# Cross-attention scores as three fp32r products of two-part queries and keys

## The diff under test

The queries are scaled in place in PSUM. ScalarE rounds them into `q_hi` (both 128-row halves of a job with one copy that also reorders), VectorE writes the rest into `q_lo`, and only then is the job's pair of banks given back. The keys are split likewise, the rounded part on ScalarE ahead of the queries, the rest on VectorE behind the first job's scaling. Each score product becomes three fp32r products. `pT_lo` gets another order of its dimensions, since it shares its place with `q_lo`.

```diff
-        qT = at("qT", [P, DT, T], rS)
+        q_hi, q_lo = at("q_hi", [P, TT, DT, P], rS, F32R), at("q_lo", [P, TT, DT, P], rX + 16 * KB, F32R)
+        k1_hi, k1_lo = at("k1_hi", [P, DT, MEM], rY + 40 * KB, F32R), at("k1_lo", [P, DT, MEM], rK, F32R)
-        pT_lo = at("pT_lo", [P, MT, XH_, T], rX + 16 * KB, F32R)
+        pT_lo = at("pT_lo", [P, TT, MT, XH_, P], rX + 16 * KB, F32R)
...
+        q_scaled, q_rounded, Q0 = dtx, softplus, 2
...
                         for kk in range(2):
-                            last = nc.tensor.matmul(b[:, i * MEM:(i + 1) * MEM], qT[:, 2 * h + kk, m * P:(m + 1) * P],
-                                                    k1[:, 2 * h + kk, :], start=(kk == 0), stop=(kk == 1))
+                            for n, (qq, ww) in enumerate(((q_hi, k1_hi), (q_hi, k1_lo), (q_lo, k1_hi))):
+                                last = nc.tensor.matmul(b[:, i * MEM:(i + 1) * MEM], qq[:, m, 2 * h + kk, :], ww[:, 2 * h + kk, :],
+                                                        start=(kk == 0 and n == 0), stop=(kk == 1 and n == 2))
...
                 if step == 3:
-                    pe.wait_ge(q_ready, DT)
+                    pe.wait_ge(q_ready, 1 + 4)
...
             copy(v1_hi[:], v1[:]).then_inc(v1_split, 1)
+            copy(k1_hi[:], k1[:]).then_inc(q_rounded, 1)
+            for i in range(4):
+                j = JOBS["q1"] + i
+                act.wait_ge(q_scaled, Q0 + i + 1)
+                copy(q_hi[:, :, 2 * i:2 * i + 2, :].rearrange("p m k q -> p k m q"),
+                     g_bank[:, 2 * (j % 2):2 * (j % 2) + 2, :].rearrange("p k (m q) -> p k m q", m=TT)).then_inc(q_rounded, 1)
...
                 for f in range(2):
-                    ins = v.tensor_tensor(qT[:, 2 * i + f, :], g_bank[:, 2 * (j % 2) + f, :], rstd[:], ALU.mult)
-                    if f == 0:
-                        ins.then_inc(q_ready, 1)
-                    else:
-                        done(ins, q_ready, g_free[j % 2])
+                    g = g_bank[:, 2 * (j % 2) + f, :]
+                    ins = v.tensor_tensor(g, g, rstd[:], ALU.mult)
+                done(ins, q_scaled)
+                if i == 0:
+                    dve.wait_ge(q_rounded, Q0 + 1)
+                    v.tensor_tensor(k1_lo[:], k1[:], k1_hi[:].bitcast(F32), ALU.subtract).then_inc(q_ready, 1)
+                dve.wait_ge(q_rounded, Q0 + 1 + i + 1)
+                for f in range(2):
+                    k = 2 * i + f
+                    ins = v.tensor_tensor(q_lo[:, :, k, :], g_bank[:, 2 * (j % 2) + f, :].rearrange("p (m q) -> p m q", m=TT),
+                                          q_hi[:, :, k, :].bitcast(F32), ALU.subtract)
+                done(ins, q_ready, g_free[j % 2])
```

More of the change, by code:

```diff
@@ L1490, in _ @@
                             pe.wait_ge(v1_split, V1_SPLIT0 + 2 + MT * (TT - 1) + mm + 1)
-                        last = nc.tensor.matmul(b, vv[:, mm, i * P:(i + 1) * P], pp[:, mm, i // 2, :],
+                        last = nc.tensor.matmul(b, vv[:, mm, i * P:(i + 1) * P], pp[:, :, mm, i // 2, :] if q == 2 else pp[:, mm, i // 2, :],
                                                 start=(q == 0 and mm == 0), stop=(q == 2 and mm == 1))
@@ L3103, in p_rest @@
                     dve.wait_ge(pT_ready, MT * m + mm + 1)
-                    done(v.tensor_tensor(pT_lo[:, mm, :, m * P:(m + 1) * P], b, pT_hi[:, mm, :, m * P:(m + 1) * P].bitcast(F32),
+                    done(v.tensor_tensor(pT_lo[:, m, mm], b, pT_hi[:, mm, :, m * P:(m + 1) * P].bitcast(F32),
                                          ALU.subtract), v1_split, t_free[BANK[r]])
```

## The program it belongs to

```python
def memory_cross_attention(q_in, m_in, w_q, w_kv, w_o):
    q = (q_in @ w_q).reshape(bsz, s, XATTN_HEADS, XATTN_HEAD_DIM)      # 512 tokens, 4 heads of 256
    k, v = jnp.split(m_in @ w_kv, 2, axis=-1)                          # 256 memory rows
    ...
    scores = jnp.einsum("bshd,bmhd->bhsm", q.astype(jnp.float32), k.astype(jnp.float32))
    probs = jax.nn.softmax(scores * (XATTN_HEAD_DIM ** -0.5), axis=-1).astype(v.dtype)
    o = jnp.einsum("bhsm,bmhd->bshd", probs, v).reshape(bsz, s, D_MODEL)
    return o @ w_o
```

## Baseline

| what | value |
|---|---|
| median of 3 runs | 1640.48 us |
| profiled execution, its own time | 1641.67 us |
| its span | 1640.0 us |
| mean granted TensorE clock | 0.999 |
| PE busy | 1614.0 us (98%) |
| DVE busy | 1054.2 us (64%) |
| ACT busy | 665.4 us (41%) |
| POOL busy | 1050.4 us (64%) |
| chain of waits, PE's share | 86% |

### Its profile

How to read it: one execution, slowest core, us unless ns; L and a number is a source line. 1 busy time by engine, 2 the same in 40 slices (tenths; PEclk the granted TensorE clock), 3 DMA queues, 4 the chain that set the end, 5 groups by cost and what they waited for, 6 DMA issues and landing times.

```text
span 1640.0 us, 23143 instructions
## 1 busy us (share of the span) xinstructions
PE 1614.0 (98%) x8429; PEld 1365.1 (83%) x8429; DVE 1054.2 (64%) x1641; ACT 665.4 (41%) x1164; POOL 1050.4 (64%) x793
## 2 busy tenths in 40 slices
PE   6999999999999999999999999999999999999998
PEld 5887887888888989999988888886878878877887
DVE  5323948774647745735747997999646886556614
ACT  5421247421324623523544456665313245555301
POOL 7676674567657784784765888787468653334664
PEclk9999999999999999999999999999999999999999
DMA  6333333322343242342334333222243322111231
GB/s 213 111 123 104 128 103 105 102 91 90 102 154 103 78 138 68 104 131 76 102 104 129 86 94 103 78 78 78 79 153 100 91 74 78 52 52 52 78 122 58
DMA packets 183225, 162.56 MB, mean 99 GB/s; under 512 B 7636, under 2 KB 174160, under 8 KB 182608
## 3 DMA queue, kind: packets, MB, share of 16 engines
q1 hardware_dynamic: 182920, 161.10, 31.4%
q10 hardware_dynamic: 200, 0.06, 0.0%
HBM read 155.87 MB, written 4.23 MB: 98 GB/s over the span
## 4 chain that ended last, share of the span: by engine, by line
PE 86%; DVE 9%; ACT 2%; POOL 1%; issue 1%; DMA 1%; DVEq 0%; SPq 0%; ACTq 0%; POOLq 0%
PE g_bank L1092 49%; PE g_bank L1509 10%; PE g_bank L1116 5%; PE g_bank L1141 3%; DVE t_bank L3298 2%; PE g_bank L1572 2%; PE t_bank L1509 2%; PE t_bank L1856 2%; PE g_bank L1726 1%; PE t_bank L1868 1%; PE t_bank L1452 1%; PE t_bank L1845 1%; DVE acc L2872 1%; PE t_bank L1657 1%; PE g_bank L1282 1%
## 5 line engine op out<-in xcount | busy, mean ns | idle before, releaser
L858 POOL TENSOR_TENSOR w_lo<-w_raw,w_hi 128x512 fp32r<-128x512 f32 x264 | 369.6, 1432 | 5.5
L841 POOL TENSOR_SCALAR w_hi<-w_raw 128x2048 fp32r<-128x2048 f32 x67 | 133.5, 1992 | 362.5 <-PE g_bank L1092 150.4
L1092 PE MATMUL g_bank<-x_hi,w_hi 128*128 128x512 f32 (+1 forms) x912 | 362.8, 398 | 0.6 <-DVEq L2742 0.2
L1092 PE MATMUL g_bank<-x_hi,w_lo 128*128 128x512 f32 (+1 forms) x912 | 353.7, 388 | 0.0
L1092 PE MATMUL g_bank<-x_lo,w_hi 128*128 128x512 f32 (+1 forms) x912 | 353.5, 388 | 0.0
L1092 PEld LDWEIGHTS g_bank<-x_hi,w_hi 128*128 128x128 f32 x912 | 171.3, 188 | 38.3 <-issue 4.8
L1092 PEld LDWEIGHTS g_bank<-x_hi,w_lo 128*128 128x128 f32 x912 | 171.2, 188 | 34.8
L1092 PEld LDWEIGHTS g_bank<-x_lo,w_hi 128*128 128x128 f32 x912 | 171.4, 188 | 33.9 <-issue 1.4
L3298 DVE SCALAR_TENSOR_TENSOR t_bank<-hc,cols,t_bank 128x512 f32<-128x512 f32 x280 | 187.0, 750 | 4.5 <-DVE hc L3282 2.7
L992 POOL TENSOR_TENSOR w_lo<-w_raw,w_hi 128x512 fp32r<-128x512 f32 x100 | 127.5, 1309 | 67.5 <-ACT w_hi L2389 67.5
L1092 PE MATMUL g_bank<-y_hi,w_hi 128*128 128x512 f32 x288 | 113.8, 395 | 0.0
(11 more groups left out here) (581 smaller groups left out, 3876.6 us busy)
## 6 DMA issues: line engine op xcount, KB each, us to landing
w_raw<-w_gate_up SPq DMA_DIRECT2D x44, 512.0 KB, 5.0
w_raw<-a_w_in SPq DMA_DIRECT2D x44, 512.0 KB, 4.4
w_raw<-b_w_in SPq DMA_DIRECT2D x38, 512.0 KB, 4.5
w_raw<-w_in SPq DMA_DIRECT2D x28, 512.0 KB, 4.6
w_raw<-w_kv SPq DMA_DIRECT2D x16, 512.0 KB, 4.3
w_raw<-w_out_mix SPq DMA_DIRECT2D x16, 512.0 KB, 6.6
w_raw<-w_down SPq DMA_DIRECT2D x16, 512.0 KB, 4.1
w_raw<-a_w_out SPq DMA_DIRECT2D x16, 512.0 KB, 4.4
```

The lines of the kernel that those rows point to most:

```text
L841: nc.gpsimd.tensor_scalar(w_hi[:, par], w_raw[:, par], 1.0, 0.0, ALU.mult, ALU.add).then_inc(pool_chain, 1)
L858: last = nc.gpsimd.tensor_tensor(w_lo[:, par, s], w_raw[:, par, s], w_hi[:, par, s].bitcast(F32), ALU.subtract)
L1092: last = nc.tensor.matmul(g_bank[:, 2 * pair + f if banks is None else banks[f], 0:n], ww[:, k0 + k, ws], xk, start=(k == 0 and q == 0), s ...
```

## Forecast, written ahead of the run

The prediction took TensorE, busy 98% of the span, to bound the kernel. Waits of 2.0 and 2.4 us less a saving of 2.3 us gave +2.1 us, 1642.6 us, range 1640.2 to 1645.2 us.

## On the chip

The kernel needs nearly the same time, 0.27% more.

The kernel after takes 1645.43 us (median of 15 runs, 1644.15 to 1647.30), the kernel before 1641.11 us (median of 15). The ratio is 1.0027, with a 95% interval of 1.0019 to 1.0035: slower by 4.3 us, between 3.1 and 5.7 us. The profiled execution after took 1645.43 us, and its span is 1643.7 us.

A forecast was written before the change was run, and what follows sets the result against it.

The forecast's parts named there:

- the second wait: Before the first scores, TensorE waits for the last query job's scaling, ScalarE copy, two rests and hand-overs: 2.4 us.
- The saving: In the four cross-attention score blocks, 24 fp32r products (2.9 us) replace eight plain fp32 ones (3.45 us): about 2.3 us saved.
- The two waits: TensorE waits before the third query job (about 2.0 us) and before the first scores (2.4 us).
- the first wait: Before the third query job, TensorE wants the first job's bank near 390.4, freed at 392.4: about 2.0 us.
- what the prediction feared of both: The reordering, rounding copy and the scaling written back into PSUM run longer than the profile's rows; part of the slower case.
- the sum: Over the whole kernel, 2.0 + 2.4 - 2.3 = +2.1 us, giving 1642.6 us, no change by 0.2%.
- a slow restart as its way to the slower side: TensorE restarts slowly behind both waits; with longer copy and scaling, 0.7 us per wait, 1644.0 us; chance of slower 0.26.

## Afterwards

### Why the prediction was wrong

It said no change, +2.1 us to 1642.6 us (1640.2 to 1645.2); measured were 1645.43 us, slower by 4.3 us. It had started from 1640.48 us, the median of three runs of the kernel before, where 15 runs give 1641.11 us; so 0.6 us of the 2.8 us that its time was off are the base, and 2.2 us the change. The main cause of the outcome is that the queries now pass through three steps on two engines before TensorE may go on, so that it stands twice: 1.54 us for the bank of the first query job and 2.45 us for the last job's queries, 4.26 us in all with the restarts. With the first score block's last head fed the queries of the head before, which takes away the second wait alone, the kernel came to 1642.95 us, 1.0010 of the kernel before. With two edits more, the keys' rest moved behind the second query job and the probabilities normalised in another form, it came to 1641.31 us, 0.9999.

In what follows, "the stretch" reaches from the sum of the squares ahead of the query jobs to the first product with the output weights. It holds all that was changed, and grew by 5.28 us between the two profiled executions.

- The saving was right: eight plain fp32 products were put at 3.45 us a block, 24 fp32r ones at 2.9 us, 2.3 us in all. A block took 2.88 us, and the part of the stretch that holds three of the four blocks fell by 1.75 us.
- The two waits were right: 2.0 and 2.4 us were forecast, 4.4 us; measured were 1.54 and 2.45 us, 4.26 us with the restarts. That the sums are so near is in part luck, since the first wait was put 0.46 us too long and the restarts, 0.27 us, were left out. The keys' rest was sized at 2.9 us by the values' rest, which runs beside a GpSimd split; it met an idle GpSimd and took 2.29 us, so the first wait was shorter (with that operation moved away it fell to 0.30 us). The second came out as forecast. The copy that rounds and reorders took 1.02 us, no more than a plain one, and the scaling written back to PSUM 1.30 us for two, as into SBUF: what the prediction feared of both did not happen.
- What failed is the sum, which ended with the waits and the score blocks and put nothing for what comes behind either. Two terms were missing, 1.85 us and, in some runs, 1.5 us.
- The first is the work behind the scores, 1.85 us. The score blocks are shorter now, the third block's four normalising products took 5.84 us on VectorE (3.88 us before), and the last block's four, which had met an idle GpSimd before (1.14 us), met a weight split (5.24 us). TensorE waited 1.26 us before the fourth transposes and lost 0.4 us more at the product with the probabilities' rests. In a form that also writes out a sum, the same products took 0.47 us each whatever GpSimd did, that wait went, and the stretch fell by 1.5 us. The kernel's time did not fall with it beyond its noise (1645.87 us, interval 1.0016 to 1.0036); in its profiled execution the last transfer of the output took 1.1 us longer to land, which took most of the gain back. So this part is shown in the trace and not in the time. That the shorter blocks moved the normalise onto the split is argued from the starts; shown is that the collision stays (5.23 and 5.28 us) when either of the other waits is taken away or cut to 0.30 us.
- The second is TensorE's clock: the sum let TensorE run on at its old pace behind the second wait. In the profiled execution it did not: around the restart (1.5 us behind it in the kernel after, just ahead of it in two of the experiments) the granted clock fell to half (1.2 in place of 2.4 GHz) for about 3.4 us, and 17 products that take 2.04 us took 3.53 us. The clock halved in all three profiled executions with this wait, and in none of the three without it; in two of those the same products ran at full clock. So the wait cost about 4.1 us there: the stretch of the profiled execution without it was 4.24 us shorter. The median without it was 2.5 us lower, with a noise of some 2 us. The prediction had a slow restart as its way to the slower side, at 0.7 us for each wait, which was half of what it came to behind the second. The Trainium skill (TensorE: Matmul & The Clock Gate, What's actually happening) says that TensorE's clock is gated between these two levels by how busy it has been of late; the trace agrees, with 0.51 in the window behind the wait and 1.00 ahead of it and after.
- The four terms make 4.26 - 2.35 + 1.5 + 1.85 = +5.3 us in the profiled execution, and 5.28 us is what the stretch grew. Without the fall of the clock they make +3.8 us. The median's +4.3 us, with an interval of 3.1 to 5.7 us, holds both. The mean clock of each run says that most were probably without the fall: 11 of 15 show 0.999, with a median of 1645.32 us, and four 0.998, with 1646.37 us, and a fall takes 0.001 off the mean. So for the median the late normalise is the likelier of the two missing terms; how much each weighs in the time is not shown.

### What to carry to other kernels

An operand that is split into two parts costs the steps that make it, and on a kernel that stands on TensorE these count once for every place where TensorE has nothing else to do in order: price the chain from the last product of the operand to its first use, and what frees the bank, before the products that get cheaper. A wait of TensorE can cost more than its length: in three profiled executions the products behind a wait of 2.45 us ran at half clock, 1.5 us on top, so the range should reach that far. And where a saving shifts VectorE's work against GpSimd's, look at which VectorE operations run longer beside it: here the plain scaling of an SBUF tile did (0.35 to 1.99 us), and the form that also writes out a sum did not (0.47 us). An edit that is made to price one wait can move something else, here the end of the kernel by 1.1 us: compare the traces from end to end before the median is read.

### What the runs showed of the hardware that was not expected

- A wait of 2.45 us was followed by a fall of the clock in all three profiled executions that had it; the wait of 1.5 us for the first query job's bank was followed by none in the three that had it (1.50 to 1.54 us). By the mean clocks of the runs, the longer wait of the kernel after probably had no fall behind it in most of its 15 runs.
- A VectorE product of an SBUF tile with a column, written to SBUF (128x256, fp32), took 0.35 us at its shortest and up to 1.99 us beside GpSimd's weight splits; four in a row 1.14 us and 3.9 to 5.9 us. With a sum written out it took 0.47 to 0.48 us in all 32 cases of two kernels. The Trainium skill (SBUF — State Buffer, Who interferes with whom) has it that the plain form can take a port pair which GpSimd uses too, and that the one that comes second is held up until the other's instruction is done; the trace agrees, since three of the last four products took 4.03 us, 1.34 us each, and GpSimd's four weight rests beside them 5.14 us, 1.29 us each.
- The same collisions stand in the kernel before (4.84 and 3.88 us for the second and third block), where TensorE had other work and did not wait for them.
- VectorE's subtraction of two SBUF tiles of 128x2048 took 2.29 us while GpSimd stood and 2.65 to 2.98 us beside its weight splits; the four weight rests beside it took 7.1 us, where others took 5.0 to 5.2 us.
